# Norm products moved from GpSimd to VectorE, tile turns placed differently, and another order of PSUM banks, in a two-block kernel

## The chip, the cores and the metric

The kernel runs on one core of a Trainium2 chip. TensorE (matmuls and transposes), VectorE, ScalarE, GpSimd and SyncE (which issues the weights' loads) run their own instruction streams and wait for each other on semaphores. In the profile's rows they are PE (PEld for its weight loads), DVE, ACT, POOL and SP. The metric is the device time of one execution, in microseconds.

## The reference

One token stream of 512 tokens of width 1024 passes a first block (two hybrid layers, each an attention and mLSTM mixer followed by an MLP of width 4096) and its final norm; then a second block of two layers on the same tokens and 256 context tokens, with modulated norms. All of it is float32. What the change touches is the modulated norm in front of each layer of the second block, and the final norm of the first:

```python
def rms_norm_2(x, g, eps=EPS):
    y = x * lax.rsqrt(jnp.mean(x * x, axis=-1, keepdims=True) + eps)
    return y * g

# end of the first block
x = rms_norm(x, final_norm_w)
# second block, layer i (0: latent attention "mla", 1: gated linear attention "gla")
sx, scx, gx = modulation(c, ada_w[i], ada_b[i])          # rows of width 1024, for the tokens
sc, scc, gc = modulation(c_ctx, ada_w[i], ada_b[i])      # the same for the context
hx = rms_norm_2(x, norm_g[i]) * (1 + scx) + sx
hc = rms_norm_2(ctx, norm_g[i]) * (1 + scc) + sc
yc, yx = mixer(hc, hx)
x, ctx = x + gx * yx, ctx + gc * yc
```

## The kernel before

**Tiles.** Tokens are cut into tiles of 128: t = 0 to 3 are the tokens (XT = 4), t = 4 and 5 the context (T = 6). A tile has 128 partitions by 1024 columns and is worked on in two halves of 512 columns. Float32 products are made of three matmuls on a high and a low part of each operand (`mm3`, lines 740 to 742). ScalarE makes the high part of a weight unit (`act_split`, line 702), VectorE the low part (`dve_split`, line 713), one unit ahead of TensorE; ScalarE's part waits until TensorE is done with the unit two before it.

**Order.** Nothing is scheduled at run time. Each engine has a program (`pe_program`, `act_program`, `dve_program`, `pool_program`) that issues its instructions in one fixed order, and waits are by name (`q.wait_ge(S.added, key)`). A result that ScalarE or VectorE must read before a PSUM bank is used again is written in `self.full[bank]`, and `pe_bank` waits for it.

**The modulated norm.** For each tile and half: the product of the residual with a gain row (`pool_mod_tile`, line 973, into `mod_z`), a square with its sum (ScalarE, line 981), a mean (VectorE) and a root (ScalarE), then a reciprocal (line 1001) and the scaling and shift in one instruction for each half (`dve_mod_tile`, line 1007, VectorE). TensorE turns the tile with eight transposes into two banks (`pe_mod_tile`, line 1022), ScalarE copies out the high part (`act_mod_upper`, line 1031), VectorE subtracts to get the low part (`dve_mod_lower`, line 1039). The banks are given by `mod_banks`.

**The stage between the blocks.** It lies in the last chunk of the second MLP's second product: output half g = 0 or 1, two weight units each, four token tiles each, so sixteen steps n = 8g + 4u + t of twelve matmuls. The sum of step n = 4 to 7 and 12 to 15 is added into the residual by VectorE (line 2004), from banks 4 to 7 in turn (`SIDE`). The three engines' work of this stage is issued by n: `act_between`, `dve_between` and the condition in `pe_mlp`; GpSimd's is `pool_between`. GpSimd first makes the gain rows (lines 968 and 2140), then the four context products, then for each half and token tile one product with the first block's norm row (line 2153 or 2158) and one with the gain row (line 973). The context tiles are turned after steps 7 and 8. The token tiles are turned in `pe_latents`, each just before one step of the first-half product of the latents ("l0"), whose six steps take the tiles in the order 4, 5, 0, 1, 2, 3. Steps write to the banks `bank["l0"]` = 0 to 5, and the turned token tiles all go through the two banks left over, 6 and 7.

**The GLA stage.** The output product of the latent attention (`pe_mla_output`) also has two halves of two units, six tiles each. VectorE multiplies each sum with a gate (line 2835) and adds it to the residual (line 2841), GpSimd makes the product with the gain row (line 973), VectorE scales. The first tile is turned before the last step of this product, and in `pe_gla_values` each of tiles 1 to 5 is turned after the step of the tile before it, all through the two banks that the values' product leaves free.

Of the kernel before, what the change touches and what calls it, by code (L numbers as in the profile page):

```python
# [18 lines left out]
T = XT + CT  # L19
# [573 lines left out]
class Kernel(Layout):  # L593
# [376 lines left out]
    def pool_mod_tile(self, q, i, t, half):  # L970
# [3 lines left out]
                          ALU.mult).then_inc(*S.gained.of((("mod", i), t, half)))  # L974
# [23 lines left out]
    def dve_mod_tile(self, q, i, t):  # L998
# [5 lines left out]
        for half in range(2):  # L1004
            sl = slice(512 * half, 512 * half + 512)
            q.wait_ge(S.gained, (st, t, half))
# [907 lines left out]
    def pe_mlp(self, q, l):  # L1914
# [3 lines left out]
        for c in range(5):  # L1918
# [4 lines left out]
            for g in range(2 * (c > 0)):  # L1923
# [3 lines left out]
                for n, (end, t) in enumerate(product):  # L1927
# [4 lines left out]
                    if l + 1 == DEPTH and c == 4 and 8 * g + n in (7, 8):  # L1932
                        self.pe_mod_tile(q, 0, 8 * g + n - 3)
# [180 lines left out]
    def mod_banks(self, i, t):  # L2114
        if i == 0 and t >= XT:
            return (0, 1)
        used = self.bank["l0"] if i == 0 else self.bank["v"][0]
        return [b for b in range(8) if b not in used]
# [10 lines left out]
    def pool_between(self, q):  # L2129
# [11 lines left out]
        q.wait_ge(S.context_load, 0)  # L2141
        for t in range(XT, T):
            for half in range(2):
                self.pool_mod_tile(q, 0, t, half)
        for half in range(2):
            for t in range(XT):
                sl = slice(512 * half, 512 * half + 512)
                q.wait_ge(S.added, (l, 3, half, t))

                q.wait_ge(S.normed, (st, XT + min(t, 1), 1))  # L2150
                q.wait_ge(S.mod_product, (l, 11))
                if half:
                    q.e.tensor_tensor(self.xg[:, t, :], self.x[:, t, sl], self.norm_row[:, sl], ALU.mult).then_inc(*S.gained.of(("between", t, 1)))
                self.pool_mod_tile(q, 0, t, half)
                if half == 0:
                    q.wait_ge(S.gained, (st, t, 0))
                    q.wait_ge(S.square, ("between", t, 0))
                    q.e.tensor_tensor(self.x[:, t, sl], self.x[:, t, sl], self.norm_row[:, sl], ALU.mult).then_inc(*S.gained.of(("between", t, 0)))
# [6 lines left out]
    def act_gained_square(self, q, t, half):  # L2165
        sl = slice(512 * half, 512 * half + 512)
        q.wait_ge(self.S.gained, ("between", t, half))
# [8 lines left out]
    def act_between(self, q, n):  # L2176
# [10 lines left out]
        if n in (7, 8):  # L2187
            self.act_mod_upper(q, 0, n - 3)
# [1500 lines left out]
```

## Time and profile before

| | |
|---|---|
| time, three runs | 2530.51, 2533.86, 2534.94 us (median 2533.86) |
| the profiled execution | 2536.46 us |
| its span in the trace | 2534.6 us |
| TensorE busy | 2394.8 us, 94% |
| VectorE, ScalarE, GpSimd busy | 1277.2, 1016.1, 368.0 us |
| mean granted clock of TensorE | 0.981 |

Times in the rows are microseconds from the start of the span. A row of the order of time has start, duration, engine, line, operation, output and inputs with their shapes; in brackets the idle time before it and what ended it. The clock granted to TensorE is a share of 2.4 GHz. Matmul rows overlap: one that shows 0.39 us is followed by the next 0.23 us after its start.

### The profile page before, as it was taken

What the parts mean: (1) busy time and instruction counts of PE and PEld (TensorE: products, weight loads), DVE (VectorE), ACT (ScalarE), POOL (GpSimd) and SP (SyncE); (2) the same over time, 40 slices, a digit from 0 to 9 for tenths busy, and PEclk for the clock granted to TensorE, in tenths of its full rate; (3) what the DMA queues carried; (4) which work ended last, traced back from release to release, by engine and by line L of the source; (5) the groups of instructions that cost most, each with busy time, mean ns of one, the idle gap of its engine ahead of it and who ended that gap; (6) DMA issues with size and microseconds to landing.
All of it is one profiled execution on the core that took longest, in us unless ns stands there. A gap on an engine that the chain in (4) does not pass through costs nothing.

```text
span 2534.6 us, 31442 instructions
## 1 busy us (share of the span) xinstructions
PE 2394.8 (94%) x12615; PEld 1921.6 (76%) x12615; DVE 1277.2 (50%) x2559; ACT 1016.1 (40%) x1841; POOL 368.0 (15%) x429
## 2 busy tenths in 40 slices
PE   7999999999999999999999999899999989899767
PEld 6767777877777867777887877688778878788546
DVE  4464665543343445466443433623666665452584
ACT  3344323432232344433342332443555553373662
POOL 1012000100001112100100001500333343001230
PEclk9999999999999999999999999899999999999889
DMA  4222222334433222222233334221000103122001
GB/s 160 76 67 76 70 88 91 103 115 150 150 117 116 80 88 71 68 71 91 101 124 134 133 133 153 78 72 36 19 19 1 35 18 114 38 91 74 28 9 50
DMA packets 104865, 209.38 MB, mean 83 GB/s; under 512 B 11225, under 2 KB 18280, under 8 KB 104592
## 3 DMA queue, kind: packets, MB, share of 16 engines
q1 hardware_dynamic: 92736, 168.31, 20.0%
q0 software_dynamic: 11984, 39.06, 4.7%
q8 instruction: 100, 1.64, 0.3%
q14 instruction: 45, 0.37, 0.0%
HBM read 205.21 MB, written 2.15 MB: 82 GB/s over the span
## 4 chain that ended last, share of the span: by engine, by line
PE 81%; DVE 10%; ACT 5%; issue 2%; POOL 1%; DMA 1%; SPq 0%; DVEq 0%; ACTq 0%; POOLq 0%
PE ps L740 23%; PE ps L742 22%; PE ps L741 22%; DVE w_lo L713 2%; PE ps L2613 2%; PE ps L2634 2%; PE ps L2037 1%; PE ps L2485 1%; PE ps L1319 1%; ACT w_hi L702 1%; PE ps L1341 1%; PE ps L1692 1%; PE ps L1329 1%; PE ps L910 1%; ACT gla_Qt L3255 1%
## 5 line engine op out<-in xcount | busy, mean ns | idle before, releaser
L713 DVE TENSOR_TENSOR w_lo<-w_stage,w_hi 128x1024 fp32r<-128x1024 f32 (+4 forms) x328 | 376.2, 1189 | 533.5 <-ACT w_hi L702 531.3
L702 ACT ACTIVATE w_hi<-w_stage 128x1024 fp32r<-128x1024 f32 (+4 forms) x328 | 313.4, 1004 | 449.3 <-PE ps L742 449.3
L740 PE MATMUL ps<-hx_hi,w_hi 128*128 128x512 f32 (+2 forms) x1080 | 427.1, 395 | 2.8 <-DVE hx_lo L875 2.8
L741 PE MATMUL ps<-hx_lo,w_hi 128*128 128x512 f32 (+2 forms) x1080 | 415.2, 384 | 0.0
L742 PE MATMUL ps<-hx_hi,w_lo 128*128 128x512 f32 (+2 forms) x1080 | 414.9, 384 | 0.0
L740 PEld LDWEIGHTS ps<-hx_hi,w_hi 128*128 128x128 f32 (+1 forms) x1080 | 201.7, 187 | 59.3 <-issue 18.9
L742 PEld LDWEIGHTS ps<-hx_hi,w_lo 128*128 128x128 f32 (+1 forms) x1080 | 201.8, 187 | 42.7
L741 PEld LDWEIGHTS ps<-hx_lo,w_hi 128*128 128x128 f32 (+1 forms) x1080 | 202.0, 187 | 40.7 <-issue 1.4
L740 PE MATMUL ps<-w_hi,hx_hi 128*128 128x512 f32 (+1 forms) x512 | 206.2, 403 | 4.9 <-DVE hx_lo L1039 4.9
L740 PE MATMUL ps<-w_hi,hidden_hi 128*128 128x512 f32 x512 | 202.9, 396 | 0.0
L742 PE MATMUL ps<-w_hi,hidden_lo 128*128 128x512 f32 x512 | 200.1, 391 | 0.0
L741 PE MATMUL ps<-w_lo,hidden_hi 128*128 128x512 f32 x512 | 200.0, 391 | 0.0
L742 PE MATMUL ps<-w_hi,hx_lo 128*128 128x512 f32 (+1 forms) x512 | 197.8, 386 | 0.0
L741 PE MATMUL ps<-w_lo,hx_hi 128*128 128x512 f32 (+1 forms) x512 | 197.6, 386 | 0.0
L2661 POOL TENSOR_TENSOR mla_prob<-mla_prob,tiny 128x768 f32<-128x768 f32 (+1 forms) x96 | 112.7, 1186 | 339.2 <-DVE tiny L2719 339.2
L740 PEld LDWEIGHTS ps<-w_hi,hidden_hi 128*128 128x128 f32 x512 | 96.7, 189 | 37.8 <-issue 18.5
L740 PEld LDWEIGHTS ps<-w_hi,hx_hi 128*128 128x128 f32 x512 | 97.4, 190 | 35.2 <-issue 17.9
L742 PEld LDWEIGHTS ps<-w_hi,hx_lo 128*128 128x128 f32 x512 | 97.2, 190 | 20.1
L742 PEld LDWEIGHTS ps<-w_hi,hidden_lo 128*128 128x128 f32 x512 | 96.5, 189 | 20.5
L741 PEld LDWEIGHTS ps<-w_lo,hidden_hi 128*128 128x128 f32 x512 | 96.7, 189 | 19.3
L741 PEld LDWEIGHTS ps<-w_lo,hx_hi 128*128 128x128 f32 x512 | 97.3, 190 | 17.2
L2712 DVE TENSOR_REDUCE tiny<-ps 128x1 f32<-128x768 f32 (+1 forms) x96 | 74.5, 776 | 54.0 <-PE ps L742 53.9
(474 smaller groups left out, 4210.0 us busy)
## 6 DMA issues: line engine op xcount, KB each, us to landing
w_stage<-in_w_ff SPq DMA_DIRECT2D x64, 1024.0 KB, 5.3
w_stage<-in_w_in SPq DMA_DIRECT2D x44, 1024.0 KB, 5.0
ada_stage<-in_ada_w POOLq DMA_DIRECT2D x24, 1024.0 KB, 5.6
w_stage<-in_gla_w_in SPq DMA_DIRECT2D x12, 1024.0 KB, 5.1
w_stage<-in_w_out SPq DMA_DIRECT2D x8, 1024.0 KB, 5.1
w_stage<-in_mla_w_in SPq DMA_DIRECT2D x6, 1024.0 KB, 5.3
w_stage<-in_w_proj_att SPq DMA_DIRECT2D x4, 1024.0 KB, 5.0
w_stage<-in_w_proj_mlstm SPq DMA_DIRECT2D x4, 1024.0 KB, 5.1
```

The costliest lines, as they stand in the source:

```text
L702: q.e.activation(hi[:, k, :], self.staged(i)[:, k, :], ACT.Copy).then_inc(*S.w_hi.of(part))
L713: q.e.tensor_tensor(lo[:, k, :], self.staged(i)[:, k, :], hi[:, k, :].bitcast(F32), ALU.subtract).then_inc(*S.w_lo.of(part))
L740: e.matmul(out, a[0], b[0], start=start, stop=False)
L741: e.matmul(out, a[0], b[1], start=False, stop=False)
L742: return e.matmul(out, a[1], b[0], start=False, stop=stop)
L910: last = q.e.matmul(self.ps[:, b, j * P:(j + 1) * P], tiles[lo + j][:, k * P:(k + 1) * P], diag[:, lo + j, :], start=True, stop=True)
L1319: q.e.matmul(self.ps[:, b, 0:n], self.qT[rows, g, i * P:(i + 1) * P], self.kT[rows, g, 0:n], start=True, stop=True).then_inc(*S.scores.of( ...
L1329: last = q.e.transpose(self.ps[:, 6 + c, j * P:(j + 1) * P], self.prob[u % 2][c][:, j * P:(j + 1) * P], self.ident)
L2613: last = q.e.transpose(s[:, j * P:(j + 1) * P], p[:, j * P:(j + 1) * P], self.ident)
L2634: last = q.e.matmul(self.ps[c * LV:(c + 1) * LV, b, 0:P], self.mla_v[g % 2][k0 // P + j][:, 2 * p + c, :], self.mla_probT[(2 * u + c) % 3] ...
L2661: q.e.tensor_tensor(p, p, ls.broadcast_to([P, n]), ALU.mult).then_inc(*S.mla_normed.of((g, u)))
L2712: q.e.tensor_reduce(mx, self.pair(2 * (u % 2))[:, 0:n], AX_X, ALU.max).then_inc(*S.dve.of())
```

## The change

The products with the norms' rows that belong to the second half of a token tile, and all of the context's in the first modulated norm, are issued by VectorE in place of GpSimd: four for the context at n = 5, two for each token tile at n = 12 to 15 (behind the addition), and in the GLA stage one for each of the six tiles (behind the second half's addition). GpSimd keeps the first halves. ScalarE's squares wait for VectorE's product where they waited for GpSimd's. The context tiles are turned after steps 8 and 9 in place of 7 and 8, and ScalarE's and VectorE's copies of them move along. Tiles turned in the stage between the blocks alternate between banks 2, 3 and 0, 1, and the latents' products start at bank 4: "l0" has banks 4, 5, 6, 7, 0, 1, and the second group 2 to 7. At the end of the stage VectorE makes the low part of tile 0 before it scales tile 3. In the GLA values each tile is turned one step earlier, before the product step of the tile ahead of it.

```diff
+    def made_gained(self, i, t, half):
+        by_dve = half == 1 or i == 0 and t >= XT
+        return self.S.dve if by_dve else self.S.gained
+
-    def pool_mod_tile(self, q, i, t, half):
+    def gained_tile(self, q, i, t, half):
         S, sl = self.S, slice(512 * half, 512 * half + 512)
         q.wait_ge(S.mod_gain_row, (i, "all"))
         q.e.tensor_tensor(self.mod_z[i][t][:, sl], self.second_tiles()[t][:, sl], self.mod_gain[i][self.cond_of(t)][:, sl],
-                          ALU.mult).then_inc(*S.gained.of((("mod", i), t, half)))
+                          ALU.mult).then_inc(*self.made_gained(i, t, half).of((("mod", i), t, half)))
...
-                    if l + 1 == DEPTH and c == 4 and 8 * g + n in (7, 8):
-                        self.pe_mod_tile(q, 0, 8 * g + n - 3)
+                    if l + 1 == DEPTH and c == 4 and 8 * g + n in (8, 9):
+                        self.pe_mod_tile(q, 0, XT + 8 * g + n - 8)
...
     def mod_banks(self, i, t):
-        if i == 0 and t >= XT:
-            return (0, 1)
-        used = self.bank["l0"] if i == 0 else self.bank["v"][0]
-        return [b for b in range(8) if b not in used]
+        if i == 0:
+            return ((2, 3), (0, 1), (2, 3), (0, 1), (0, 1), (2, 3))[t]
+        return [b for b in range(8) if b not in self.bank["v"][0]]
...
-        for half in range(2):
-            for t in range(XT):
-                sl = slice(512 * half, 512 * half + 512)
-                q.wait_ge(S.added, (l, 3, half, t))
-                q.wait_ge(S.normed, (st, XT + min(t, 1), 1))
-                q.wait_ge(S.mod_product, (l, 11))
-                if half:
-                    q.e.tensor_tensor(self.xg[:, t, :], self.x[:, t, sl], self.norm_row[:, sl], ALU.mult).then_inc(*S.gained.of(("between", t, 1)))
-                self.pool_mod_tile(q, 0, t, half)
-                if half == 0:
...
+        for t in range(XT):
+            sl = slice(0, 512)
+            q.wait_ge(S.added, (l, 3, 0, t))
+            q.wait_ge(S.normed, (st, XT + min(t, 1), 1))
+            q.wait_ge(S.mod_product, (l, 11))
+            self.gained_tile(q, 0, t, 0)
...
     (dve_between)
+        if n == 5:
+            q.wait_ge(S.context_load, 0)
+            for t in range(XT, T):
+                for half in range(2):
+                    self.gained_tile(q, 0, t, half)
...
-        if n in (7, 8):
-            self.dve_mod_lower(q, 0, n - 3)
+        if n in (8, 9):
+            self.dve_mod_lower(q, 0, XT + n - 8)
         if n >= 12:
-            t = n - 12
+            t, sl = n - 12, slice(512, 1024)
+            q.wait_ge(S.added, (DEPTH - 1, 3, 1, t))
...
+            q.e.tensor_tensor(self.xg[:, t, :], self.x[:, t, sl], self.norm_row[:, sl], ALU.mult).then_inc(*S.dve.of(("between", t, 1)))
+            self.gained_tile(q, 0, t, 1)
             if t:
                 self.dve_mod_tile(q, 0, t - 1)
...
     def dve_between_end(self, q):
+        self.dve_mod_lower(q, 0, 0)
         self.dve_mod_tile(q, 0, XT - 1)
-        for t in range(2):
-            self.dve_mod_lower(q, 0, t)
+        self.dve_mod_lower(q, 0, 1)
...
-        turn, bank = Turn(range(8)), {}
+        turn, bank = Turn([4, 5, 6, 7, 0, 1, 2, 3]), {}
         bank["l0"], bank["l1"] = turn.take(T), turn.take(T)
...
     (pool_mla_output)
-        for g in range(2):
-            for t in range(T):
-                q.wait_ge(S.added, ("mla", g, t))
-                self.pool_mod_tile(q, 1, t, g)
+        for t in range(T):
+            q.wait_ge(S.added, ("mla", 0, t))
+            self.gained_tile(q, 1, t, 0)
...
     (dve_mla_output, second half)
                     self.dve_mla_add(q, g, t)
+                    q.wait_ge(S.added, ("mla", 1, t))
+                    self.gained_tile(q, 1, t, 1)
...
     (pe_gla_values)
             for t in range(1, T):
+                self.pe_mod_tile(q, 1, t)
                 next(product)
-                self.pe_mod_tile(q, 1, t)
```

## Rows read from the trace of the kernel before

**Rows 1.** The page, part 1: busy us, share of the span, instructions.
```profile
PE 2394.8 (94%) x12615; PEld 1921.6 (76%) x12615; DVE 1277.2 (50%) x2559; ACT 1016.1 (40%) x1841; POOL 368.0 (15%) x429
```

**Rows 2.** By stretch: length, busy PE PEld DVE ACT POOL (instructions), clock, DMA share, GB/s.
```profile
1599.40:1614.95 15.55, 10.39 (x42) 8.33 (x41) 12.83 (x15) 8.31 (x16) 10.00 (x7) 0.78 0.03 4
1614.95:1631.30 16.35, 16.35 (x73) 13.33 (x71) 7.59 (x9) 8.84 (x23) 13.22 (x11) 1.00 0.25 81
1631.30:1655.00 23.70, 17.03 (x82) 13.77 (x82) 18.75 (x29) 11.06 (x24) 5.96 (x5) 0.86 0.05 14
1655.00:1700.00 45.00, 45.00 (x280) 40.31 (x279) 8.29 (x14) 17.59 (x32) 0.00 (x0) 1.00 0.29 84
2161.20:2194.70 33.50, 26.46 (x126) 21.27 (x125) 18.19 (x30) 11.21 (x23) 4.21 (x6) 0.95 0.05 9
2180.40:2184.10 3.70, 3.70 (x9) 2.94 (x10) 0.45 (x1) 0.00 (x0) 0.00 (x0) 0.54 0.48 75
```

**Rows 3.** Order of time, TensorE, 1599 to 1615 us.
```profile
1604.11 1.12 PE L1022 MATMUL ps<-constant_columns,modulated_ctx 128*128 128x128 f32 x4 [4.60 <-DVE modulated_ctx L1007]
1605.79 1.12 PE L1022 MATMUL ps<-constant_columns,modulated_ctx 128*128 128x128 f32 x4 [0.56 <-DVE modulated_ctx L1007]
...
1614.95 0.39 PE L740 MATMUL ps<-w_hi,hidden_hi 128*128 128x512 f32 x1
```

**Rows 4.** Order of time, GpSimd and VectorE, 1598 to 1609 us.
```profile
1598.51 2.37 POOL L2140 TENSOR_TENSOR gain_row_x<-gain_row_x,between_gain_row 128x1024 f32<-128x1024 f32 x1
...
1602.42 3.31 DVE L1007 SCALAR_TENSOR_TENSOR modulated_ctx<-modulated_ctx,tiny,shift_row_ctx 128x512 f32<-128x512 f32 x2 [0.48 <-POOL modulated_ctx L973]
...
1605.84 3.27 DVE L1007 SCALAR_TENSOR_TENSOR modulated_ctx<-modulated_ctx,tiny,shift_row_ctx 128x512 f32<-128x512 f32 x2
```

**Rows 5.** Order of time, TensorE, 1631 to 1655 us.
```profile
1632.97 0.63 PE L1022 MATMUL ps<-constant_columns,modulated_x 128*128 128x128 f32 x4 [1.54 <-DVE x_residual L2004]
1637.46 1.09 PE L1022 MATMUL ps<-constant_columns,modulated_x 128*128 128x128 f32 x4 [3.86 <-DVE x_residual L2004]
...
1643.94 1.23 PE L1022 MATMUL ps<-constant_columns,modulated_x 128*128 128x128 f32 x8 [1.27 <-DVE hx_lo L1039]
```

**Rows 6.** Order of time, VectorE, 1621 to 1637 us.
```profile
1621.74 3.43 DVE L713 TENSOR_TENSOR w_lo<-w_stage,w_hi 128x1024 fp32r<-128x1024 f32 x2 [7.37 <-ACT w_hi L702]
...
1632.14 0.68 DVE L2004 TENSOR_TENSOR x_residual<-ps,x_residual 128x512 f32<-128x512 f32 x1
1632.74 0.15 DVE L1001 RECIPROCAL tiny<-tiny 128x1 f32<-128x1 f32 x1
1632.93 3.47 DVE L1007 SCALAR_TENSOR_TENSOR modulated_x<-modulated_x,tiny,shift_row_x 128x512 f32<-128x512 f32 x2
...
1636.63 0.68 DVE L2004 TENSOR_TENSOR x_residual<-ps,x_residual 128x512 f32<-128x512 f32 x1
```

**Rows 7.** One line's instructions: duration ns min/median/max, first and last start.
```profile
L973 POOL TENSOR_TENSOR modulated_x<-x_residual,gain_row_x x8: 1291/1408/1738, 1607.0 to 1638.6; 128x512 f32<-128x512 f32 x8
...
L1007 DVE SCALAR_TENSOR_TENSOR gla_modulated<-gla_modulated,tiny,gla_shift_row x12: 739/750/1216, 2155.9 to 2176.6; 128x512 f32<-128x512 f32 x12
L1007 DVE SCALAR_TENSOR_TENSOR modulated_x<-modulated_x,tiny,shift_row_x x8: 746/1753/1798, 1629.1 to 1642.5; 128x512 f32<-128x512 f32 x8
...
L1896 DVE TENSOR_TENSOR gate_b<-gate_b,mixed_att x16: 691/693/695, 388.1 to 1208.5; 128x512 f32<-128x512 f32 x16
```

**Rows 8.** Order of time, VectorE and TensorE, 2150 to 2195 us.
```profile
2155.14 0.69 DVE L2835 TENSOR_TENSOR gated_out<-ps,mod_gate_x 128x512 f32<-128x512 f32 x1 [1.30 <-PE ps L742]
...
2162.80 1.29 DVE L1039 TENSOR_TENSOR hx_lo<-ps,hx_hi 128x512 fp32r<-128x512 f32 x2 [1.06 <-ACT hx_hi L1031]
...
2168.82 0.47 PE L740 MATMUL ps<-w_hi,hx_hi 128*128 128x512 f32 x1 [1.07 <-DVE hx_lo L1039]
...
2177.30 2.35 DVE L713 TENSOR_TENSOR w_lo<-w_stage,w_hi 128x1024 fp32r<-128x1024 f32 x2
...
2180.40 0.51 PE L740 MATMUL ps<-w_hi,hx_hi 128*128 128x512 f32 x1 [2.63 <-DVE hx_lo L1039]
```

More of the change, by code:

```diff
@@ L1005, in dve_mod_tile @@
             sl = slice(512 * half, 512 * half + 512)
-            q.wait_ge(S.gained, (st, t, half))
+            q.wait_ge(self.made_gained(i, t, half), (st, t, half))
             q.e.scalar_tensor_tensor(z[:, sl], z[:, sl], r, self.mod_shift[i][c][:, sl], ALU.mult, ALU.add).then_inc(*S.mod_scaled.of((st, t, half)))
@@ L2140, in pool_between @@
         q.e.tensor_tensor(gain[:, :], gain[:, :], self.norm_row[:, :], ALU.mult).then_inc(*S.mod_gain_row.of((0, "all")))
-        q.wait_ge(S.context_load, 0)
-        for t in range(XT, T):
-            for half in range(2):
-                self.pool_mod_tile(q, 0, t, half)
-        for half in range(2):
-            for t in range(XT):
-                sl = slice(512 * half, 512 * half + 512)
-                q.wait_ge(S.added, (l, 3, half, t))
-                q.wait_ge(S.normed, (st, XT + min(t, 1), 1))
-                q.wait_ge(S.mod_product, (l, 11))
-                if half:
-                    q.e.tensor_tensor(self.xg[:, t, :], self.x[:, t, sl], self.norm_row[:, sl], ALU.mult).then_inc(*S.gained.of(("between", t, 1)))
-                self.pool_mod_tile(q, 0, t, half)
-                if half == 0:
-                    q.wait_ge(S.gained, (st, t, 0))
-                    q.wait_ge(S.square, ("between", t, 0))
-                    q.e.tensor_tensor(self.x[:, t, sl], self.x[:, t, sl], self.norm_row[:, sl], ALU.mult).then_inc(*S.gained.of(("between", t, 0)))
+        for t in range(XT):
[4 more added lines that the diff above has]
+            self.gained_tile(q, 0, t, 0)
+            q.wait_ge(S.gained, (st, t, 0))
+            q.wait_ge(S.square, ("between", t, 0))
+            q.e.tensor_tensor(self.x[:, t, sl], self.x[:, t, sl], self.norm_row[:, sl], ALU.mult).then_inc(*S.gained.of(("between", t, 0)))
     def act_between_square(self, q, t, half):
@@ L2166, in act_gained_square @@
         sl = slice(512 * half, 512 * half + 512)
-        q.wait_ge(self.S.gained, ("between", t, half))
+        q.wait_ge(self.S.dve if half else self.S.gained, ("between", t, half))
         self.act_mod_square(q, self.between_gained(t, half), self.mlp_junk[:, sl], self.mod_sum(t, half), (("mod", 0), t, half))
@@ L2186, in act_between @@
                 self.act_mod_root(q, 0, t)
-        if n in (7, 8):
-            self.act_mod_upper(q, 0, n - 3)
+        if n in (8, 9):
+            self.act_mod_upper(q, 0, XT + n - 8)
         if 8 <= n < 12:
@@ L2212, in dve_between @@
                 self.dve_mod_tile(q, 0, t)
-        if n in (7, 8):
-            self.dve_mod_lower(q, 0, n - 3)
+        if n in (8, 9):
+            self.dve_mod_lower(q, 0, XT + n - 8)
         if n >= 12:
-            t = n - 12
+            t, sl = n - 12, slice(512, 1024)
+            q.wait_ge(S.added, (DEPTH - 1, 3, 1, t))
+            q.wait_ge(S.row_load, "between")
+            q.wait_ge(S.normed, (st, T - 1, 1))
+            q.wait_ge(S.mod_product, (DEPTH - 1, 11))
+            q.e.tensor_tensor(self.xg[:, t, :], self.x[:, t, sl], self.norm_row[:, sl], ALU.mult).then_inc(*S.dve.of(("between", t, 1)))
+            self.gained_tile(q, 0, t, 1)
             if t:
@@ L2799, in pool_mla_output @@
         self.pool_gate_weights(q)
-        for g in range(2):
-            for t in range(T):
-                q.wait_ge(S.added, ("mla", g, t))
-                self.pool_mod_tile(q, 1, t, g)
+        for t in range(T):
+            q.wait_ge(S.added, ("mla", 0, t))
+            self.gained_tile(q, 1, t, 0)
     def dve_mla_output(self, q, lower):
+        S = self.S
         for _ in lower:
```

## The prediction

> **What bounds the kernel.** I read the page's busy times first, then the busy times by stretch around the three places that the diff touches, then the order of time on each engine there. TensorE is busy for 94% of the span [rows 1], so the kernel gets shorter only where TensorE stands still, or runs at the lower clock after a standstill. The stretches show where [rows 2]. I write n = 0 to 15 for the sixteen product steps of the last widening chunk (twelve matmuls each; six of them, n = 10 to 15, take 16.35 us without a gap, so 2.72 us one), T0 to T5 for the turning of one modulated tile (eight transposes, about 0.8 us), j0 to j5 for the six first-half steps of the latents' product. From the end of n = 7 to the start of n = 10 TensorE is busy 10.39 of 15.55 us at granted clock 0.78. From the end of n = 15 to the start of j4 it is busy 17.03 of 23.70 us at 0.86. In the first half of the GLA values it is busy 26.46 of 33.50 us at 0.95. Between and behind these the stretches are full at clock 1.00.
>
> Who ends each wait: in the first stall TensorE waits 4.60 us, then 0.56 us, for VectorE's scaling of context tile 4 [rows 3], which itself waits for GpSimd's gain row and product [rows 4]. In the second it waits 1.54 and 3.86 us before the two halves of T0, and what ends both is VectorE's addition into the residual [rows 5]. That is a wait for a bank: T0 goes to banks 6 and 7, the two that the latents' product leaves free, and these hold the sums of n = 14 and n = 15 until VectorE adds them. VectorE is late with them because each tile costs it 4.49 us (addition to addition), of which the pair of scalings is 3.47 us [rows 6]. In the GLA stage each product step waits 1.07 us or more for the low part of the tile turned just before it, and the fourth 2.63 us, since a weight split stands ahead of that low part on VectorE [rows 8].
>
> **The price of a product.** On GpSimd one of 128x512 takes 1.41 us in the median. On VectorE a product of the same shape, both inputs in SBUF, takes 0.69 us [rows 7]; the next instruction starts 0.60 us after it [rows 6]. VectorE's scaling takes 0.75 us in the GLA stage, and 1.75 us in the median where GpSimd multiplies beside it [rows 7]. I take 0.60 for products back to back and 0.72 where the next waits for the result, because GpSimd should be done before VectorE's products of the second token half begin: six of its eight first-half products, at 1.3, follow T5, so they end near 1619.6, and VectorE's begin after 1621 (part B). So the scalings fall to 0.75 too. The upper bound for either is 1.75.
>
> The Trainium skill ("SBUF — State Buffer", section "SBUF: two separate sides") says that VectorE operations with two SBUF inputs and GpSimd operations hold a shared port pair exclusively, and the other blocks. Were that lock met at every product it would cost up to one GpSimd product more each, and the sum below would turn negative (last rival). The row's 1.0 us between 0.75 and 1.75 goes in that direction, though it is less than a whole product.
>
> **Part A, context tiles: 3.0 us.** T4 and T5 are turned after n = 8 and n = 9, where they came after 7 and 8. n = 8 needs nothing new, so TensorE runs on to 1602.1. VectorE now has to wait for the gain row, ready at 1600.88 [rows 4]; then four products (2.4), the addition of n = 6 that stands behind them (0.6), a reciprocal (0.2) and two scalings (1.5): 1605.6 to 1605.7. The old pair ended at 1605.74 [rows 4]. So T4's second half begins when it did, with 2.72 us of product already behind it, and TensorE has stood for 3 us, not 5.2. The low clock shows after 4.6 us of standing, and after 2.63 us too [rows 2, 8]; I keep it, for some 0.3 us less. n = 10 then starts near 1611.9, where it started at 1614.95 [rows 3]. The wait for the gain row holds up only that addition, whose bank n = 10 wants 8 us later. T4's and T5's high and low parts now stand behind the n = 8 split on ScalarE and VectorE; j0 wants them 15 us later. Bounds: four products and two scalings at 1.75 end 6.6 us later, a loss of 3.6; a clock that stays up makes it a gain of 4.6.
>
> **Part B, token tiles: 7.7 us.** TensorE ends n = 11 near 1617.4; the split behind it (ScalarE 2.0, VectorE 1.3 more, without most of the 3.43 that GpSimd makes of it [rows 6]) ends near 1621.2. Then VectorE's work per tile: addition 0.72, two products 1.2, reciprocal and scalings 1.6, two small ones 0.3 = 3.8 us (first tile 2.3, since its scaling comes a step later). That is under 4.49 in spite of two products more, as the scalings fall from 3.47 to 1.4. Step ends: 1623.5, 1627.3, 1631.1, 1634.9. Tile 0 is scaled by 1626.9. TensorE ends n = 15 near 1628.2 and T0, now to banks 2 and 3, goes at once; T1 to banks 0 and 1. T2 (banks 2 and 3 again) must wait for the low part of tile 0: ScalarE's last root and high part 1.0, low part 1.2, so 1637.1. VectorE then has the scaling of tile 3 (1.6), low part 1 (1.2), a split (2.3), low part 2 (1.2) and half of low part 3 (0.6), which j4 needs since its bank 0 held T3: 1644.2. TensorE itself, with four turns, four steps and a 1.6 us wait at T2, is there at 1643.9. So 16.0 us stand where 23.70 stood [rows 2]. j5 and everything behind shift as a whole: TensorE is full from 1655 to 1700 [rows 2], and the split that j5's successor needs is done 7 us ahead. The latents' new bank order has no cost of its own that I can find; where it hides is the copying out of the latents under that full stretch. Bounds: scalings that stay at 3.47 for each of the four tiles put 8.3 us back (a loss of 0.6); no wait but work gives 9.6.
>
> **Part C, GLA: 2.3 us.** The six second-half products move to VectorE, each behind its addition: 6 x 0.72 = 4.3 us on the engine that paces this stage. Some 1.6 fall into VectorE's own waits for TensorE (1.30 the longest [rows 8]); 2.3 more into its three waits for ScalarE's high parts (1.06 the first [rows 8]), because ScalarE starts on the addition while VectorE multiplies. The split, at 2177.30 before [rows 8], so starts near 2177.7, low part 3 ends near 2181.2. T4 must wait for it (the turned tiles still share two banks), TensorE stands some 2.8 us before it, and the low clock follows as in [rows 2]. But from T4's second half on (2181.7), j3, T5, j4 and j5 run without the waits behind T4 and T5 (1.07 each for the like wait at T1 [rows 8]): four steps and turns of 9.0 and 1.7 for the low clock, 10.7, where 14.3 stood from 2180.40 [rows 8]. End near 2192.4, for 2194.70. Bounds: none of the 4.3 hidden, a loss of 1.6; clock up, a gain of 4.
>
> GpSimd gives up 18 products, off the path: nothing stands behind them on its queue but the next stage's work. No DMA moves on any queue.
>
> **Sum.** 3.0 + 7.7 + 2.3 = 13.0 us. The profiled execution took 2536.46 us (span 2534.6), so 2523.5 for one like it. The median of the runs is 2.6 us below that: 2533.86 - 13.0 = 2520.9, say 2521.
>
> **Rivals.**
> - *GLA gives nothing* (0.18): VectorE paces the stage, and its six products find less cover than I count. For it: its low parts end all of TensorE's waits there. Against: VectorE itself stands idle for 1.06 us before the first low part [rows 8]. A and B alone give 10.7, with C at its lower bound 9.1: 2523 to 2525.
> - *The scalings stay slow* (0.07): if the 1.75 us is not GpSimd's doing, B falls to -0.6 and A to 1.0: 2.7 us in all, 2531. For it: most scalings of the stage are slow. Against: the shortest there is 0.746, and the GLA stage has the same instruction at 0.75 [rows 7].
> - *No change* (0.07): the waits come back behind the last root, on which ScalarE holds the high part of tile 0 (T2), or behind banks in the new order. It takes 8 us there; I find 1.6. 2529 to 2534.
> - *Slower* (0.05): the products meet GpSimd at the shared access and cost 1.75 each, 1.06 more: 18 x 1.06 = 19 against 13, so 2540. It turns at 0.72 more per product, 1.41 us. Against it: GpSimd has no work after its first-half products. By the Trainium skill's lock (the SBUF page above) it would be 18 x 1.29 = 23 against 13, an estimate of 2544; the trace's 1.75 stays below that.
>
> **Numbers.** The forecast has 0.63. About 0.2% (5 us) is what a measurement can tell from no change. Faster: 0.63 + 0.18 and a little of "no change" that falls short of it = 0.83; same 0.12 (the slow scalings, the rest of no change); slower 0.05. The range goes from clocks that stay up in A and C (16.3 gained, 2517.6) and B's upper bound (1.9 more, 2515.7) to 2530, where the slow scalings and most of no change begin: some 0.17 is left out above it.
>
> **What would show it.** Right: T4 starts after n = 8, with 3 us of wait in place of 5.2; T0 follows n = 15 without a wait; VectorE's scalings at 0.75 and 3.8 us from addition to addition; the stretch from n = 15 to j4 at 16 us; in the GLA stage no wait before j4 and j5, one near 2.8 before T4. Wrong: scalings above 1.2 us with GpSimd idle; T0 waiting for a scaling; the GLA split starting more than 17.5 us after T0's transposes ended (16.1 before: 2177.30 less 2161.20).

## The result and the profile after

The changed kernel took 2518.47 us (median of four runs, 2515.89 to 2521.91) against 2533.32 for the kernel before (four runs): ratio 0.9944, 95% interval [0.9931, 0.9956], 14.85 us less. The forecast was 2521 us, 13.0 less. The profiled execution took 2517.73 us, its span is 2515.9 us. The page's part 1 of the changed kernel, to be set beside [rows 1]: VectorE has taken over 18 instructions, and 20.3 us have left GpSimd.

```profile
PE 2389.2 (95%) x12615; PEld 1918.6 (76%) x12615; DVE 1280.3 (51%) x2577; ACT 1015.1 (40%) x1841; POOL 347.7 (14%) x411
```

The busy times by stretch of the changed kernel, columns as in [rows 2]. The three stretches have the bounds of the prediction's parts: A from the end of n = 7 to the start of n = 10, B from the end of n = 15 to the start of j4, C the first half of the GLA values.

```profile
1599.43:1609.39 9.96, 7.57 (x42) 5.98 (x40) 8.79 (x15) 6.32 (x12) 4.32 (x3) 1.00 0.00 0
1625.81:1642.88 17.07, 14.85 (x82) 12.26 (x80) 15.94 (x32) 9.77 (x22) 0.00 (x0) 1.00 0.04 10
2146.95:2178.02 31.07, 26.39 (x128) 20.94 (x126) 20.65 (x34) 11.11 (x23) 0.34 (x3) 0.95 0.06 9
```

They were 15.55, 23.70 and 33.50 us long. So A gave 5.6, B 6.6 and C 2.4 us, 14.6 in all, which is the difference of the medians within its scatter. Clocks of 0.78 and 0.86 have become 1.00 in A and B: TensorE's busy time for the same work fell from 10.39 to 7.57 us in A and from 17.03 to 14.85 in B, so some 5 of the 12.2 us there are the clock and the rest is waiting. TensorE's order of time, at the turns T4, T5, n = 10, T0, T2, j4, and in the GLA values T2, T4 and T5 (T3 waits as T2 does):

```profile
1604.69 1.32 PE L1027 MATMUL ps<-constant_columns,modulated_ctx 128*128 128x128 f32 x8 [2.38 <-DVE modulated_ctx L1012]
...
1608.60 1.04 PE L1027 MATMUL ps<-constant_columns,modulated_ctx 128*128 128x128 f32 x8
1609.39 0.48 PE L740 MATMUL ps<-w_hi,hidden_hi 128*128 128x512 f32 x1
...
1625.81 1.04 PE L1027 MATMUL ps<-constant_columns,modulated_x 128*128 128x128 f32 x8
...
1635.43 1.23 PE L1027 MATMUL ps<-constant_columns,modulated_x 128*128 128x128 f32 x8 [2.22 <-DVE hx_lo L1044]
...
1642.88 0.39 PE L740 MATMUL ps<-w_hi,hx_hi 128*128 128x512 f32 x1
...
2154.74 1.23 PE L1027 MATMUL ps<-constant_columns,gla_modulated 128*128 128x128 f32 x8 [1.08 <-DVE hx_lo L1044]
...
2166.32 1.69 PE L1027 MATMUL ps<-constant_columns,gla_modulated 128*128 128x128 f32 x8 [2.53 <-DVE hx_lo L1044]
...
2171.66 1.04 PE L1027 MATMUL ps<-constant_columns,gla_modulated 128*128 128x128 f32 x8
```

Each wait of [rows 3, 5] has an answer. T4's 4.60 and 0.56 us are one wait of 2.38. T0's 1.54 and 3.86 us for additions are gone: T0 follows n = 15 at once. A wait of 2.22 us has come up before T2, for the low part of tile 0. VectorE's order of time in the stage between the blocks, and its GLA split:

```profile
1600.68 2.50 DVE L978 TENSOR_TENSOR modulated_ctx<-context_residual,gain_row_ctx 128x512 f32<-128x512 f32 x4 [0.19 <-POOL gain_row_x L2144]
...
1603.88 1.41 DVE L1012 SCALAR_TENSOR_TENSOR modulated_ctx<-modulated_ctx,tiny,shift_row_ctx 128x512 f32<-128x512 f32 x2
...
1616.28 3.52 DVE L713 TENSOR_TENSOR w_lo<-w_stage,w_hi 128x1024 fp32r<-128x1024 f32 x2 [2.58 <-ACT w_hi L702]
...
1622.35 0.68 DVE L2009 TENSOR_TENSOR x_residual<-ps,x_residual 128x512 f32<-128x512 f32 x1
1623.07 0.69 DVE L2222 TENSOR_TENSOR between_gained<-x_residual,between_gain_row 128x512 f32<-128x512 f32 x1
1623.68 0.68 DVE L978 TENSOR_TENSOR modulated_x<-x_residual,gain_row_x 128x512 f32<-128x512 f32 x1
...
1624.47 1.42 DVE L1012 SCALAR_TENSOR_TENSOR modulated_x<-modulated_x,tiny,shift_row_x 128x512 f32<-128x512 f32 x2
...
1626.12 0.68 DVE L2009 TENSOR_TENSOR x_residual<-ps,x_residual 128x512 f32<-128x512 f32 x1
...
1634.59 1.29 DVE L1044 TENSOR_TENSOR hx_lo<-ps,hx_hi 128x512 fp32r<-128x512 f32 x2 [0.85 <-ACT hx_hi L1036]
...
2163.22 2.35 DVE L713 TENSOR_TENSOR w_lo<-w_stage,w_hi 128x1024 fp32r<-128x1024 f32 x2
```

A pair of scalings takes 1.42 us where it took 3.47 [rows 6]; from addition to addition it is 3.77 us, with two products more, where it was 4.49.

### The profile page after: what moved, and what is told of

It reads as the page before. It is cut to its first block, busy times and chain, and to the rows that moved or that the text cites. A ratio compares the mean times of both kernels' runs of the same rounds, so it can differ in the third digit from the quotient of the medians.

```text
span 2515.9 us, 31448 instructions
## 1 busy us (share of the span) xinstructions
PE 2389.2 (95%) x12615; PEld 1918.6 (76%) x12615; DVE 1280.3 (51%) x2577; ACT 1015.1 (40%) x1841; POOL 347.7 (14%) x411
## 3 DMA queue, kind: packets, MB, share of 16 engines
q8 instruction: 100, 1.64, 0.3%
## 4 chain that ended last, share of the span: by engine, by line
PE 81%; DVE 10%; ACT 5%; issue 2%; DMA 1%; POOL 1%; SPq 0%; DVEq 0%; ACTq 0%; POOLq 0%
PE ps L740 23%; PE ps L742 22%; PE ps L741 22%; DVE w_lo L713 2%; PE ps L2620 2%; PE ps L2641 2%; PE ps L2042 1%; PE ps L2492 1%; PE ps L1324 1%; PE ps L1346 1%; ACT w_hi L702 1%; PE ps L1697 1%; PE ps L1334 1%; PE ps L910 1%; ACT gla_Qt L3263 1%
## 5 line engine op out<-in xcount | busy, mean ns | idle before, releaser
L742 PEld LDWEIGHTS ps<-w_hi,hidden_lo 128*128 128x128 f32 x512 | 96.2, 188 | 20.3
L741 PEld LDWEIGHTS ps<-w_lo,hidden_hi 128*128 128x128 f32 x512 | 96.2, 188 | 19.1
```

The lines of the kernel that those rows point to most:

```text
L741: e.matmul(out, a[0], b[1], start=False, stop=False)
L742: return e.matmul(out, a[1], b[0], start=False, stop=stop)
```

## The experiments

Every kernel below is the changed kernel with one edit; its stretches are read as above, in microseconds. "Costs" and "gains" of a stretch are against 9.96, 17.07 and 31.07; ratios (with the 95% interval) are against the kernel before on the same chip. The intervals of most kernels overlap that of the changed kernel, and medians of different kernels come in part from different chips, so what an edit does is read from the stretches. They come from one profiled execution of each kernel; outside the three stretches these executions took between 2458.3 and 2465.7 us.

### The banks

```diff
-            return ((2, 3), (0, 1), (2, 3), (0, 1), (0, 1), (2, 3))[t]
+            return ((6, 7), (6, 7), (6, 7), (6, 7), (0, 1), (2, 3))[t]
-        turn, bank = Turn([4, 5, 6, 7, 0, 1, 2, 3]), {}
+        turn, bank = Turn(range(8)), {}
```

> The changed kernel, but the turned token tiles go through banks 6 and 7 again and the latents start at bank 0. Theory (the bank wait is a large part of the second stall, and it is VectorE's pace that sets it): T0's halves wait for the additions of n = 14 and 15 again, so T0 ends near 1631.3 in place of 1626.6, and T2 must wait for tile 1's low part: the stretch from the end of n = 15 to the start of j4 grows from 17.1 to between 20.5 and 22 us, the kernel by 3.5 to 5 us. Rival (with VectorE's scalings fast, the additions come early enough and the banks no longer matter): the stretch stays within 1 us of 17.1.

2523.86 us, ratio 0.9954 [0.9937, 0.9971]. B is 20.26 (1627.07 to 1647.33), just under the 20.5 that was expected, and A 11.55. TensorE's order of time in this kernel, T4, T5, T0 (in two halves) and T1:

```profile
1604.37 1.32 PE L1027 MATMUL ps<-constant_columns,modulated_ctx 128*128 128x128 f32 x8 [2.39 <-DVE modulated_ctx L1012]
...
1609.86 1.03 PE L1027 MATMUL ps<-constant_columns,modulated_ctx 128*128 128x128 f32 x8
...
1627.79 0.63 PE L1027 MATMUL ps<-constant_columns,modulated_x 128*128 128x128 f32 x4 [0.55 <-DVE x_residual L2009]
1631.56 0.63 PE L1027 MATMUL ps<-constant_columns,modulated_x 128*128 128x128 f32 x4 [3.14 <-DVE x_residual L2009]
1636.28 1.22 PE L1027 MATMUL ps<-constant_columns,modulated_x 128*128 128x128 f32 x8 [1.34 <-DVE hx_lo L1044]
```

The two waits of [rows 5] for additions are back, shorter, since VectorE is faster. All token tiles share two banks again, so T1 waits 1.34 us for tile 0's low part; T2 then follows without a wait, against the expectation. The new banks are worth 3.2 us in B. A's 1.6 us more is not the banks' doing: the wait before T4 is the same 2.39 us, and T5 comes 5.49 us after T4 where the changed kernel shows 3.91 (on this, the last section).

### The token tiles' products back on GpSimd

```diff
-        by_dve = half == 1 or i == 0 and t >= XT
+        by_dve = half == 1 and i == 1 or i == 0 and t >= XT
+        for t in range(XT):               # pool_between, behind the first halves
+            sl = slice(512, 1024)
+            q.wait_ge(S.added, (l, 3, 1, t))
+            q.e.tensor_tensor(self.xg[:, t, :], self.x[:, t, sl], self.norm_row[:, sl], ALU.mult).then_inc(*S.gained.of(("between", t, 1)))
+            self.gained_tile(q, 0, t, 1)
-            q.e.tensor_tensor(self.xg[:, t, :], ...)   # dve_between
-            self.gained_tile(q, 0, t, 1)
```

> The changed kernel, but the products of the second token half between the blocks stay on GpSimd; banks and context as changed. Theory (GpSimd beside it is what makes VectorE's scalings slow): scalings of a token tile are at 3.4 us a pair again where GpSimd multiplies beside them, additions some 4.5 us apart, and the stretch from n = 15 to j4 grows from 17.1 to 20 to 22 us. Rival (the banks alone gave part B, the products cost VectorE as much as they save): the stretch stays within 1 us of 17.1 or gets shorter.

2524.39 us, 0.9961 [0.9946, 0.9976], the median 5.9 us above the changed kernel's. B is 22.29 (1624.73 to 1647.02), 5.2 more. VectorE's order of time there, and T2:

```profile
1626.08 0.68 DVE L2009 TENSOR_TENSOR x_residual<-ps,x_residual 128x512 f32<-128x512 f32 x1
...
1626.87 3.50 DVE L1012 SCALAR_TENSOR_TENSOR modulated_x<-modulated_x,tiny,shift_row_x 128x512 f32<-128x512 f32 x2
...
1630.61 0.68 DVE L2009 TENSOR_TENSOR x_residual<-ps,x_residual 128x512 f32<-128x512 f32 x1
```
```profile
1636.92 1.94 PE L1027 MATMUL ps<-constant_columns,modulated_x 128*128 128x128 f32 x8 [3.07 <-DVE hx_lo L1044]
```

With GpSimd multiplying, the scaling pair is at 3.50 us again, and additions are 4.53 apart. That the products leave GpSimd is worth more to VectorE (2.1 us per scaling pair) than the two products cost it (1.2 us). Not all of the 5.2 us is VectorE's pace: behind the wait of 3.07 us TensorE runs at the low clock (0.53 granted up to T3), and T3 starts 6.49 us after T2 where the changed kernel has 3.84. So the longer waits cost 2.6 us and that spell 2.65; whether the spell belongs to the price of the products stays open.

### The context's products back on GpSimd

```diff
-        by_dve = half == 1 or i == 0 and t >= XT
+        by_dve = half == 1 and (i == 1 or t < XT)
+        for t in range(XT, T):            # pool_between, behind the gain row
+            for half in range(2):
+                self.gained_tile(q, 0, t, half)
-        if n == 5:                        # dve_between
-            ...
```

> The changed kernel, but the context's four products stay on GpSimd. Theory (part A's gain is the product step that now lies in the stall, not the products' engine): T4's scaling ends near 1605.7 in place of 1605.2, n = 10 starts 0.5 to 1 us later with the clock up, or some 2.3 later if the clock falls. Rival (the products on VectorE were what shortened the stall and kept the clock): n = 10 starts 3 us later or more, near where it did before the change, 1614.95.

2522.25 us, 0.9951 [0.9936, 0.9966]. A is 10.17, 0.2 more (0.5 to 1 was expected), with T4 waiting 1.57 and 1.03 us for its halves in place of 2.38 once:

```profile
1604.48 0.66 PE L1027 MATMUL ps<-constant_columns,modulated_ctx 128*128 128x128 f32 x4 [1.57 <-DVE modulated_ctx L1012]
1606.16 0.65 PE L1027 MATMUL ps<-constant_columns,modulated_ctx 128*128 128x128 f32 x4 [1.03 <-DVE modulated_ctx L1012]
...
1636.71 1.23 PE L1027 MATMUL ps<-constant_columns,modulated_x 128*128 128x128 f32 x8 [2.31 <-DVE hx_lo L1044]
```

In A the context's products on VectorE are thus worth next to nothing. The median is 3.8 us above the changed kernel's, but the two intervals overlap widely. Of the 3.8 us 2.0 lie in B, 19.1 long: T2 waits 2.31 us where it waited 2.22, and then runs at the low clock (0.68 granted up to T3), which costs 1.57. The rest was not seen, and whether the products have a part in it stays open.

### The context tiles turned a step earlier

```diff
-                    if l + 1 == DEPTH and c == 4 and 8 * g + n in (8, 9):
-                        self.pe_mod_tile(q, 0, XT + 8 * g + n - 8)
+                    if l + 1 == DEPTH and c == 4 and 8 * g + n in (7, 8):
+                        self.pe_mod_tile(q, 0, XT + 8 * g + n - 7)
```

and the same for the copies in `act_between` and `dve_between`.

> The changed kernel, but the context tiles are turned after n = 7 and 8 again; their products stay on VectorE. Theory (the product step in the stall is the gain of part A, and the longer standstill brings the low clock): TensorE waits 5 us before T4 at low clock after it, n = 10 starts 4 to 5.5 us later than 1609.4. Rival (VectorE's products shortened the wait itself): n = 10 starts at most 2 us later.

2521.64 us, 0.995 [0.9936, 0.9965]. A is 14.75, 4.8 more, close to the 15.55 of before: T4 waits 5.08 us, and the low clock follows (TensorE's busy time in A is 9.67 us for 7.57, so 2.1 of the 4.8 are the clock). So the place of the turns, and not the engine of the products, made A's gain. B is 16.6, 0.5 less, as VectorE has more time before T0. TensorE's order of time at T4 and T5, and at T4 and T5 of the GLA values:

```profile
1604.51 1.97 PE L1027 MATMUL ps<-constant_columns,modulated_ctx 128*128 128x128 f32 x8 [5.08 <-DVE modulated_ctx L1012]
1610.43 1.04 PE L1027 MATMUL ps<-constant_columns,modulated_ctx 128*128 128x128 f32 x8
...
2170.31 1.23 PE L1027 MATMUL ps<-constant_columns,gla_modulated 128*128 128x128 f32 x8 [2.52 <-DVE hx_lo L1044]
2174.14 1.04 PE L1027 MATMUL ps<-constant_columns,gla_modulated 128*128 128x128 f32 x8
```

Here C is 29.57, 1.5 less than in the changed kernel: the wait of 2.52 us before T4 is the same, but the clock stays up behind it (T5 after 3.83 us, not 5.34).

### The GLA stage: the products back, and the turns back

```diff
-        by_dve = half == 1 or i == 0 and t >= XT
+        by_dve = i == 0 and (half == 1 or t >= XT)
-        for t in range(T):                # pool_mla_output
-            q.wait_ge(S.added, ("mla", 0, t))
-            self.gained_tile(q, 1, t, 0)
+        for g in range(2):
+            for t in range(T):
+                q.wait_ge(S.added, ("mla", g, t))
+                self.gained_tile(q, 1, t, g)
-                    self.gained_tile(q, 1, t, 1)   # dve_mla_output
```

> The changed kernel, but all products of the GLA norm stay on GpSimd; tiles are turned one step ahead as changed. Theory (the gain of part C comes from turning ahead, and the products on VectorE cost it a little): VectorE's split starts up to 0.5 us earlier after T0, and the stretch from T0's end to the end of j5 is 30 to 31 us where the changed kernel has 31.1. Rival (GpSimd's product lies on the path, behind the addition and ahead of the scaling): the stretch is 32 us or more.

```diff
             for t in range(1, T):         # pe_gla_values
-                self.pe_mod_tile(q, 1, t)
                 next(product)
+                self.pe_mod_tile(q, 1, t)
```

> The changed kernel, but the GLA tiles are turned after the step of the tile before, as before the change; the second halves' products stay on VectorE. Theory (turning ahead is worth the waits behind T4 and T5 and no more): the stretch from T0's end to the end of j5 is 33.5 to 34.5 us, in place of 31.1, about as long as before the change. Rival (the products on VectorE gave part C): it stays within 1 us of 31.1.

With the products back on GpSimd: 2517.53 us, 0.9938 [0.9923, 0.9953], C 30.88, so their move gives nothing there (C is 0.2 longer with it). With the turns back: 2523.7 us, 0.9959 [0.9944, 0.9974], C 33.69, as long as before. All of C's gain is in the turns. TensorE's waits in the kernel with the turns back:

```profile
2154.96 0.47 PE L740 MATMUL ps<-w_hi,hx_hi 128*128 128x512 f32 x1 [1.22 <-DVE hx_lo L1044]
2160.03 0.47 PE L740 MATMUL ps<-w_hi,hx_hi 128*128 128x512 f32 x1 [1.21 <-DVE hx_lo L1044]
2166.54 0.47 PE L740 MATMUL ps<-w_hi,hx_hi 128*128 128x512 f32 x1 [2.65 <-DVE hx_lo L1044]
2173.05 0.47 PE L740 MATMUL ps<-w_hi,hc_hi 128*128 128x512 f32 x1 [1.07 <-DVE hc_lo L1044]
2178.01 0.47 PE L740 MATMUL ps<-w_hi,hc_hi 128*128 128x512 f32 x1 [1.07 <-DVE hc_lo L1044]
```

Five waits stand where the changed kernel has three (1.08, 1.08, 2.53). A tile turned a step early leaves a step of product between its turn and its use, behind which the copies hide; the two last of 1.07 go wholly.

### GpSimd kept busy

This kernel does twelve products on GpSimd that nothing uses, while VectorE does its own.

```diff
+        for t in range(12):               # pool_between, behind the first halves
+            if t:
+                q.wait_ge(S.gained, ("spare", t - 1))
+            q.e.tensor_tensor(self.mlp_diag[:, :, :].rearrange("p a b -> p (a b)"), gain[:, 0:512], self.norm_row[:, 0:512], ALU.mult).then_inc(*S.gained.of(("spare", t)))
+                    q.wait_ge(S.gained, ("spare", 11))   # ScalarE, before it copies out the latents
```

ScalarE's wait costs nothing: the last spare product ends at 1640.5 us, and the first copy of the latents comes at 1661.8.

> The changed kernel, and GpSimd makes twelve spare products (into a tile that nobody reads) right behind its own, so that it multiplies beside VectorE in the second token half. Theory (the shared access is the price, and its absence part of the gain): VectorE's products and scalings beside it take 1.2 to 1.8 us in place of 0.69 and 0.75, GpSimd's own 1.7 to 2.3 in place of 1.3, additions are 5 to 6.5 us apart where 3.8 stand, and the stretch from n = 15 to j4 grows from 17.1 to 21 to 27 us. Rival (the slow scalings come from something else in the stage): VectorE's times and the stretch stay as they are.

2532.04 us, 0.9995 [0.9986, 1.0005]: no difference from the kernel before is left that can be measured. B is 27.6 (1625.82 to 1653.40), 10.5 more than in the changed kernel and 3.9 more than before the change; the other 3 us of the median lie outside the stretches and were not located. The additions are 8.1 us apart, where 5 to 6.5 were expected. VectorE's order of time for one token tile, and GpSimd's twelve products:

```profile
1624.99 1.27 DVE L2226 TENSOR_TENSOR between_gained<-x_residual,between_gain_row 128x512 f32<-128x512 f32 x1
1626.18 1.75 DVE L978 TENSOR_TENSOR modulated_x<-x_residual,gain_row_x 128x512 f32<-128x512 f32 x1
...
1628.04 3.23 DVE L1012 SCALAR_TENSOR_TENSOR modulated_x<-modulated_x,tiny,shift_row_x 128x512 f32<-128x512 f32 x2
...
1632.34 0.68 DVE L2009 TENSOR_TENSOR x_residual<-ps,x_residual 128x512 f32<-128x512 f32 x1
```
```profile
1620.89 19.62 POOL L2158 TENSOR_TENSOR mlp_diag<-gain_row_x,between_gain_row 128x512 f32<-128x512 f32 x12
```

VectorE's products take 1.27 and 1.75 us where they took 0.69 and 0.68, and the scaling pair 3.23 where it took 1.42, while the addition, one of whose inputs is in PSUM, stays at 0.68. GpSimd's products take 1.64 us each (19.62 / 12). Over the three tiles that meet them VectorE's products take 1.07 to 1.79 us, 1.49 in the mean: the last rival's price (1.75, the turn at 1.41) is real when GpSimd works beside VectorE. In the changed kernel only one product of tile 0 meets it (1.08 us). A scaling (1.62) and a GpSimd product (1.64) go one to one here. Alone they take 0.71 (half of 1.42) and 1.29 [rows 7], 2.0 together. The Trainium skill's exclusive lock ("SBUF — State Buffer", section "SBUF: two separate sides") would have the two take turns; the trace agrees for the larger part, with some 0.4 us of overlap in each 1.64.

### The split behind the low part

```diff
     def dve_gla_values(self, q, g):
+        if g == 0:
+            self.dve_mod_lower(q, 1, 3)
         for n, _ in enumerate(self.dve_units(q, self.halves(f"gla_v{g}"), T)):
-            if g == 0 and n < 3:
+            if g == 0 and 1 <= n < 3:
                 self.dve_mod_lower(q, 1, n + 3)
```

> The changed kernel, and in the GLA values VectorE makes low part 3 before the weight split in place of after it. Theory (that split is the last thing T4 waits for): T4's wait falls from 2.7 us to under 0.8, the clock stays up behind it, and the stretch from T0's end to the end of j5 goes from 31.1 to 26.5 to 28 us. Rival (the split is late then for the second half of the values, or T4 waits for another result): the stretch shortens by less than 1.5 us.

2514.4 us, 0.9925 [0.9908, 0.9941], the median 4.1 us below the changed kernel's. C is 27.29, 3.8 less. TensorE's T4 in it, and VectorE's low part 3 and split:

```profile
2164.33 1.23 PE L1027 MATMUL ps<-constant_columns,gla_modulated 128*128 128x128 f32 x8 [0.28 <-DVE hx_lo L1044]
```
```profile
2163.50 1.28 DVE L1044 TENSOR_TENSOR hx_lo<-ps,hx_hi 128x512 fp32r<-128x512 f32 x2
2164.70 2.35 DVE L713 TENSOR_TENSOR w_lo<-w_stage,w_hi 128x1024 fp32r<-128x1024 f32 x2
```

The wait of 2.53 us is 0.28, and the clock stays up (T5 starts 3.82 us after T4, not 5.34): 2.25 of the 3.8 us are the wait, 1.5 the clock. So a split of 2.35 us that no one wanted yet was what T4 waited for.

### The orders alone

All 18 products are back on GpSimd (the edits of the second, third and fifth experiment together); the places of the turns, the banks and the order of copies stay as changed.

> The changed kernel with all eighteen products back on GpSimd: only the turns' places, the banks and VectorE's order at the end remain of the change. Theory (the parts add up as the runs so far price them: GpSimd's products cost 0.3 us in the context stretch, 3.6 in the token stretch with an engine clock that stays up and 5.2 with one that falls, and give 0.2 back in the GLA stage): the three stretches together 62 to 63.5 us, where 72.8 stood before the change and 58.1 after it; 3 to 5 us slower than the changed kernel. Rival (the products are the larger part, and the order without them finds its results late): the stretches at 66 us or more, 8 us or more slower than the changed kernel.

2522.94 us, 0.9954 [0.994, 0.9967], the median 4.5 us above the changed kernel's. The busy times by stretch, A, B and C:

```profile
1599.79:1611.56 11.77, 9.18 (x41) 7.18 (x40) 9.93 (x11) 6.32 (x12) 10.39 (x7) 0.86 0.00 0
1628.00:1649.09 21.09, 16.75 (x81) 13.49 (x80) 19.07 (x29) 10.70 (x24) 6.55 (x5) 0.92 0.06 16
2152.46:2183.35 30.89, 26.30 (x128) 20.86 (x127) 18.24 (x30) 11.12 (x23) 4.24 (x6) 0.94 0.06 9
```

63.75 us in all, a little over the forecast 62 to 63.5, for A ran at 0.86. By the stretches (72.75 before, 58.10 in the changed kernel) the order and the banks give 9.0 us and the engine that multiplies 5.65; by the medians it is 11.05 (2533.99 before on that chip) and some 4.5. B is 4.0 longer here and A 1.8, and 3.1 us of this are spells at the low clock: T3 starts 5.29 us after T2, where the changed kernel has 3.84, and T5 4.86 us after T4's second half, where the kernel with only the context's products on GpSimd has 3.25. No kernel has the products on VectorE with the old order and banks, so what their move would give by itself is not shown.

### Further orders

On top of the change: context tile 4 is scaled ahead of tile 5's products; ScalarE makes the high parts of token tiles 0 and 1 ahead of the last roots; in the GLA stage the high and low parts of each tile move ahead of the squares and additions that they stood behind, and low parts 3 and 4 ahead of the split. The core of it:

```diff
             for half in range(2):         # dve_between, n == 5
-                    self.gained_tile(q, 0, t, half)
+                self.gained_tile(q, 0, XT, half)
+            self.dve_mod_tile(q, 0, XT)
...
+            if n == 15:                   # act_between
+                self.act_mod_upper(q, 0, 0)
...
+                    if t >= 4:            # dve_mla_output
+                        self.dve_mod_lower(q, 1, t - 3)
                     self.dve_mla_add(q, g, t)
...
+        if g == 0:                        # dve_gla_values
+            self.dve_mod_lower(q, 1, 3)
+            self.dve_mod_tile(q, 1, T - 1)
+            self.dve_mod_lower(q, 1, 4)
```

> The changed kernel with orders altered at its remaining waits: tile 4 is scaled before tile 5's products, high parts 0 and 1 are copied before the last roots, and in the GLA stage ScalarE's high parts go ahead of its squares, VectorE's low parts ahead of the additions, and low parts 3 and 4 and the last scaling ahead of the weight split. Theory (each remaining wait is an order on VectorE or ScalarE, not work): T4's wait falls from 2.4 to under 1 us, the context stretch from 10.0 to 8 to 8.5; T2's wait falls by 0.5 to 0.9, the token stretch to about 16.2; the GLA stretch from 31.1 to 24.5 to 26; the kernel 8 to 9 us faster than the changed one, 2509 to 2511. Rival (VectorE's work is the bound there, and a result made earlier makes another later): no more than the 4 us that moving the split alone gave, 2514 to 2515.

2508.68 us (2505.26 to 2515.67), 0.9905 [0.9892, 0.9919]: 9.8 us below the changed kernel, 25 below the one before. Its busy times by stretch:

```profile
1600.10:1609.88 9.78, 8.01 (x41) 5.87 (x40) 8.61 (x13) 6.34 (x12) 4.26 (x3) 1.00 0.00 0
1626.32:1642.65 16.33, 14.95 (x81) 12.22 (x80) 16.05 (x32) 9.76 (x22) 0.00 (x0) 1.00 0.05 10
2150.21:2174.09 23.88, 23.88 (x128) 19.92 (x127) 20.11 (x34) 10.86 (x23) 0.33 (x3) 1.00 0.07 12
```

In C TensorE never stands: 23.88 of 23.88 us, below the expected 24.5 to 26. B gave 0.7. A missed its forecast of 8 to 8.5: T4's wait falls from 2.38 to 0.59 us, but now T5 waits 1.16 for tile 5, whose products come later and meet GpSimd's (its two products take 2.39 us and its scalings 2.23, where tile 4's take 1.29 and 1.41):

```profile
1603.57 1.32 PE L1027 MATMUL ps<-constant_columns,modulated_ctx 128*128 128x128 f32 x8 [0.59 <-DVE modulated_ctx L1012]
1608.81 1.32 PE L1027 MATMUL ps<-constant_columns,modulated_ctx 128*128 128x128 f32 x8 [1.16 <-DVE modulated_ctx L1012]
```

The stretches give 8.1 us. This profiled execution was the longest of the five and took only 2.1 us less than the changed kernel's: between B and C, with the same work, TensorE is busy 479.9 us in place of 475.9, at a granted clock of 0.97 in place of 0.98. Where the other 1.7 of the median lie was not seen.

## Why the prediction was right

**The sum** was right within 1.9 us, 13.0 for 14.85, by its own mechanism in all three parts. Two parts were mis-sized in opposite directions, A by 2.6 and B by 1.1 us, so that the total is closer than its parts is in some measure luck; and one hangs on the other.

**Part A, 3.0 forecast, 5.6 measured.** VectorE's four products took 2.50 us (2.4 forecast), the scaling pair 1.41 (1.5), and T4 waited 2.38 us (3). The term that was off is the low clock that I kept: n = 10 was to start at 1611.9 and started at 1609.39. TensorE's work from n = 9 to n = 10 took 3.63 us at full clock. Where the low clock did follow the same wait (old banks), A was 11.55, a gain of 4.0; so 1.6 of the 2.6 us are the clock, which these runs show falling or not behind the same wait, and 0.6 are the shorter wait. The forecast credited the part's gain to the turns' later place, and the experiments agree: the turns a step earlier cost 4.8 us, the products' engine 0.2.

**Part B, 7.7 forecast, 6.6 measured.** VectorE's pace, 3.8 us a tile, came out at 3.77, with scalings at 0.71 each and products at 0.61 from start to start. What was off is T2's wait, 2.22 us and not 1.6, and the work, 14.7 (17.07 less the 2.37 from the step's end to T2) and not 14.4. The wait grew because A did better: TensorE reached T0 2.4 us before the forecast (1625.81, not 1628.2), but VectorE finished the low part of tile 0 only 1.2 before (1635.88, not 1637.1). Its start hangs on the split behind n = 11, and here a premise failed: GpSimd was to be done with its first halves by 1619.6, but worked until 1620.97, so that it slowed the split to 3.52 us and tile 0's first product to 1.08. So a part of A's surplus came back as a wait in B. How much, two other kernels show: with the GLA products on GpSimd and with the split behind the low part the clock did fall behind T4, A is 11.54, and B, in which neither differs, is 16.6 with T2 waiting 1.78 us. Of 1.58 us more in A, 0.45 come back. (Two sums of this part are a little off as written: the split's end is 1620.7 by its terms and not 1621.2, j4's start by VectorE 1644.0 and not 1644.2. No conclusion hangs on either.)

**Part C, 2.3 forecast, 2.4 measured.** The split started 16.27 us after T0 (16.1 before, 16.5 forecast), T4 waited 2.53 us (2.8) with the low clock behind it, and j4 and j5 ran without waits. That VectorE's six products fit into its own waits is right: they cost 0.2 us. The low clock that was to follow the wait before T4 did follow here, but need not (1.5 us less of C in the kernel with the context tiles turned earlier).

**The rivals.** *GLA gives nothing* would need C at 33.5; its products were indeed worthless, but the turns paid. *The scalings stay slow*: they fell to 0.71, and the token products on GpSimd brought 1.75 back (half of 3.50), so that they are GpSimd's doing is shown. *No change*: a wait behind ScalarE's high part of tile 0 exists (T2), at 2.2 us, short of the 8 that it needed. *Slower*: the mechanism is real and its price near (1.07 to 1.79 a product with GpSimd kept busy); its condition was absent but for one product.

## What to carry to other kernels

Ask of each wait which instruction stands ahead of the awaited one on its engine's queue, and which bank it is for: order and banks gave 9 of the 14.65 us in the stretches (11 by the medians) without an operation saved, and putting copies ahead of a split and of roots gave 8 more (10 by the medians). Moving work to the engine that paces a stage can speed that engine up, if the work's old place slowed it: here two products more on VectorE, 1.2 us, took 2.1 us off its scalings. With GpSimd given other products in its place the stage was 3.9 us longer than before the change, so ask what the engine that gives up the work will do next.

## What was not expected of the hardware

**The same wait, two clocks.** Before T4 TensorE waits 2.38 or 2.39 us in seven kernels that do the same there. In four of them (changed, token products on GpSimd, turns of GLA back, GpSimd busy) T5 starts 3.91 to 3.93 us after T4, at full clock (1.00 granted in the changed kernel); in the three others (old banks, GLA products on GpSimd, split behind the low part) 5.49 us after, at 0.69 in the mean. The 1.57 us between come from a spell at the lower of the clock's two levels, 1.2 of 2.4 GHz. The GLA stage's T4 shows the same behind 2.52 or 2.53 us: 5.34 us to T5 in the changed kernel (0.68 granted), 3.83 with the context tiles turned earlier (1.00). Before T2 a wait of 2.22 us left the clock up, one of 2.31 did not; waits of 3.06 and 3.07 us there were followed by the low clock, one of 3.15 (GpSimd busy) was not. After 1.55 and 1.04 us of waits the clock fell with all products on GpSimd; after 1.57 and 1.03, with only the context's there, it did not. Elsewhere in the three stretches it fell after waits of 3.68, 3.86, 4.60 and 5.08 us, and stayed up after single ones of 1.78 us and less. What decides in between stays open. With two or three such places in a kernel, 1.5 to 2.7 us each, it can account for much of the scatter of its runs (6 us here), which was not tested.

**Both sides slow.** Where VectorE's split of a weight meets GpSimd's products, the split takes 3.52 us (2.35 alone), and GpSimd's products beside VectorE's work up to 2.29 us in the changed kernel, where their median was 1.41 before [rows 7]. In the kernel with the context tiles turned earlier, where VectorE stands still for 7.86 us, the six of GpSimd's that begin in that time take 1.29 or 1.30.
